# Decoder layer on one core: gate products ahead of the fourth key block, and LayerNorm's channel sums partly on VectorE

**Trace summary.** One profiled execution on the slowest core, in us unless ns is written; L12 is line 12 of the kernel. 1 busy time (PEld: TensorE's weight loads), 2 busy tenths in 40 slices (PEclk: granted clock), 3 DMA queues, 4 the chain that ended last, 5 costly groups with the idle time before them and its releaser, 6 DMA issues.

```text
span 1243.5 us, 14380 instructions
## 1 busy us (share of the span) xinstructions
PE 1161.0 (93%) x5560; PEld 569.9 (46%) x5560; DVE 331.2 (27%) x799; ACT 183.6 (15%) x357; POOL 44.2 (4%) x86
## 2 busy tenths in 40 slices
PE   8999999998999999999989898989898989999896
PEld 6887888687343343334333333423232323333332
DVE  3795522615212122021212121221202021212113
ACT  3114212303010111111010101011010101010102
POOL 4100001200000000000000000000000000000000
PEclk9999999888899999999999999999999999999999
DMA  9389333994899999999999999999999999999993
GB/s 301 99 273 302 114 127 120 327 420 173 335 427 427 428 429 427 427 429 427 427 428 428 428 428 428 428 428 429 427 428 427 428 428 428 428 428 429 426 426 151
DMA packets 65577, 457.45 MB, mean 368 GB/s; under 512 B 5491, under 2 KB 34379, under 8 KB 40837
## 3 DMA queue, kind: packets, MB, share of 16 engines
q1 hardware_dynamic: 62576, 452.00, 88.5%
q10 hardware_dynamic: 1117, 3.04, 0.7%
q0 software_dynamic: 1856, 2.02, 0.6%
HBM read 453.71 MB, written 3.81 MB: 368 GB/s over the span
## 4 chain that ended last, share of the span: by engine, by line
DMA 48%; PE 45%; DVE 4%; ACT 1%; issue 1%; ACTq 0%; SPq 0%; POOL 0%; DVEq 0%
DMA ring<-in_w_e 47%; PE ps L1625 17%; PE ps L1320 12%; PE ps L1644 5%; PE ps L1339 3%; DVE ring L1009 2%; PE ps L1601 1%; PE ps L1592 1%; PE ps L1546 1%; PE ps L1267 1%; PE ps L1505 1%; PE ps L1256 1%; PE ps L1261 0%; PE ps L1634 0%; PE ps L1454 0%
## 5 line engine op out<-in xcount | busy, mean ns | idle before, releaser
L1625 PE MATMUL ps<-ring,mixed 128*64 128x512 f32 x1536 | 346.8, 596 | 39.6 <-DMA ring<-in_w_e 38.5
L1644 PE MATMUL ps<-ring,mixed 128*64 128x512 f32 x1024 | 229.2, 600 | 0.7 <-issue 0.7
L1625 PEld LDWEIGHTS ps<-ring,mixed 128*64 128x64 f32 x1536 | 105.1, 137 | 265.6 <-issue 182.8
L1161 DVE TENSOR_SCALAR mixed<-ps 128x512 f32<-128x512 f32 x32 | 22.1, 691 | 592.4 <-PE ps L1625 592.4
L1644 PEld LDWEIGHTS ps<-ring,mixed 128*64 128x64 f32 x1024 | 71.6, 138 | 156.2 <-issue 144.0
L733 ACT ACTIVATE mixed<-mixed 128x512 f32<-128x512 f32 x32 | 20.2, 630 | 521.6 <-DVE mixed L1161 521.6
L1601 PEld LDWEIGHTS ps<-mixed 128*128 128x128 f32 x512 | 64.9, 202 | 25.8 <-issue 24.3
L1601 PE MATMUL ps<-mixed 128*128 128x128 f32 x512 | 70.8, 294 | 1.3 <-ACT rstd L715 1.3
L743 ACT ACTIVATE mixed<-ps 64x512 f32<-64x512 f32 x64 | 37.8, 591 | 228.7 <-PE ps L1644 228.3
L1625 PE MATMUL ps<-mixed 128*64 128x512 f32 x256 | 58.2, 596 | 9.3 <-DMA mixed<-in_w_e 9.3
L1320 PE MATMUL ps<-mixed,ring 128*128 128x264 f32 x256 | 60.4, 401 | 0.3 <-ACT mixed L686 0.3
(11 more groups left out here) (305 smaller groups left out, 801.8 us busy)
## 6 DMA issues: line engine op xcount, KB each, us to landing
ring<-in_w_e SPq DMA_DIRECT2D x160, 2048.0 KB, 23.4
low<-in_w_e SPq DMA_DIRECT2D x15, 2048.0 KB, 27.5
mixed<-in_w_e SPq DMA_DIRECT2D x15, 2048.0 KB, 31.8
ring<-in_w_in SPq DMA_DIRECT2D x8, 1024.0 KB, 15.3
ring<-in_cache_mem_k SPq DMA_DIRECT2D x8, 1024.0 KB, 4.9
ring<-in_cache_mem_v SPq DMA_DIRECT2D x8, 1024.0 KB, 8.4
ring<-in_w_k SPq DMA_DIRECT2D x4, 1024.0 KB, 8.8
ring<-in_w_v SPq DMA_DIRECT2D x4, 1024.0 KB, 12.4
```

The lines of the kernel that those rows point to most:

```text
L1161: dve.tensor_scalar(g1, ps[0][:, :], LIMIT, None, ALU.min).then_inc(S["g_clamped"], 1)
L1625: m = pe.matmul(ps[gu][CAP * i:CAP * i + CAP, :], xeT[:, k, CAP * e2:CAP * e2 + CAP], w[:, D * gu + 512 * i:D * gu + 512 * i + 512], start ...
L1644: m = pe.matmul(ps[3][CAP * i:CAP * i + CAP, :], hTv[:, k % 4, CAP * (k // 4):CAP * (k // 4) + CAP], ring[:, s, D * (k % 2) + 512 * i:D * ...
```

**Timings so far.**

- time, median of 3: 1244.38 us (1243.95 to 1244.68)
- span of the profiled execution: 1243.5 us
- PE busy, whole span: 1161.0 us (93%)
- DVE busy: 331.2 us (27%)
- ACT busy: 183.6 us (15%)
- DMA, mean over the span: 368 GB/s
- stretch 83.7 to 138.6 us: PE, DVE, ACT busy: 52.64, 39.56, 20.75 us of 54.90
- granted TensorE clock in this stretch: 1.00
- DMA share in this stretch: 0.77
- stretch 460 to 1240 us: DMA share: 0.98, at 418 GB/s

**Reference program.**

```python
r = sigmoid(xc @ w_a + b_a)          # gate products, 64 columns a head
i = sigmoid(xc @ w_x + b_x)
log_a = -LRU_C * r * softplus(-lam)
a = exp(log_a)
u = sqrt(-expm1(2.0 * log_a)) * (i * xc)
h_t = a_t * h_{t-1} + u_t            # over the tokens
y_lru = hs * gelu(zg)
gc = causal_dwconv(cf_buf, za * sigmoid(zb))
y_cf = silu(layer_norm(gc, g_cf_ln, b_cf_ln))   # over 512 channels
y = concatenate([y_lru, y_cf]) @ w_out
k = rms_norm(mem) @ w_k              # 256 x 1024, also an output
v = rms_norm(mem) @ w_v
```

**Modification.**

- TensorE: three key blocks, then the gate products, the first channel sum, the fourth key block, and the four groups of key transposes with the second channel sum between the second and the third of them. Before, it was four key blocks, transposes, gates, first sum, fifth block (of values), second sum.
- Channel sums: VectorE adds the four tiles of 128 channels into one, in two instructions, and TensorE multiplies that one tile by the matrix of ones, in place of four tiles.
- ScalarE: the square of GELU goes ahead of the key copies and its tanh behind the gates' tanh; the copy of the fourth key block, the store of the keys and the copies of the transposed keys go behind the square of LayerNorm's variance.
- VectorE: the centering of LayerNorm goes ahead of GELU's last product.
- Elsewhere several semaphores of one chain each are merged into one that counts; the order there stays.

```diff
 @@ ScalarE
-            for j in range(4):
-                keep_kv(j, kvtok)
-            act.wait_ge(S["kv_kept"], 4)
-            act.dma_start(outs["mem_k"][0, 0]..., kvtok).then_inc(S["kv_stored"], 16)
             act.wait_ge(S["in_kept"], 12)
             act.activation(uv, zg, ACT.Square).then_inc(S["gelu_chain"], 1)
-            for j in range(4):
-                act.wait_ge(S["kt_turned"], j + 1)
-                act.activation(kT[:, 2 * j:2 * j + 2, :], ps[6 + j % 2]..., ACT.Copy).then_inc(S["kt_ready"], 1)
-            act.wait_ge(S["gelu_chain"], 3)
-            act.activation(uv, uv, ACT.Tanh, scale=GELU_C).then_inc(S["gelu_chain"], 1)
+            for j in range(3):
+                keep_kv(j, kvtok)
 ...
+            act.wait_ge(S["gelu_chain"], 3)
+            act.activation(uv, uv, ACT.Tanh, scale=GELU_C).then_inc(S["gelu_chain"], 1)
             act.wait_ge(S["gate_tanh"], 4)
 ...
-            act.wait_ge(S["mu_chain"], 2)
+            act.wait_ge(S["mu_chain"], 4)
             act.activation(gc, za, ACT.Square).then_inc(S["mu_chain"], 1)
+            keep_kv(3, kvtok)
+            act.wait_ge(S["kv_kept"], 4)
+            act.dma_start(outs["mem_k"][0, 0]..., kvtok).then_inc(S["kv_stored"], 16)
+            for j in range(4):
+                act.wait_ge(S["kt_turned"], j + 1)
+                act.activation(kT[:, 2 * j:2 * j + 2, :], ps[6 + j % 2]..., ACT.Copy).then_inc(S["kt_ready"], 1)
+            act.wait_ge(S["mu_chain"], 8)
+            act.activation(rstd[:, :], ps[5][:, 0:TOK], ACT.Sqrt, ...).then_inc(S["ln_chain"], 1)
             act.wait_ge(S["kv_stored"], 16)
             keep_kv(4, kvtok)
-            act.wait_ge(S["mu_chain"], 4)
-            act.activation(rstd[:, :], ps[5][:, 0:TOK], ACT.Sqrt, ...).then_inc(S["ln_chain"], 1)
 @@ VectorE
+            def add_channels(n):
+                dve.tensor_tensor(sq[:, 0:2, :], gc[:, 0:2, :], gc[:, 2:4, :], ALU.add).then_inc(S["mu_chain"], 1)
+                dve.wait_ge(S["mu_chain"], n + 1)
+                dve.tensor_tensor(sq[:, 2, :], sq[:, 0, :], sq[:, 1, :], ALU.add).then_inc(S["mu_chain"], 1)
+            dve.wait_ge(S["cf_tap"], 4 * CW)
+            dve.wait_ge(S["cf_smp"], 1)
+            dve.wait_ge(S["freed"], freed_after(START["in"] + 7))
+            add_channels(0)
             dve.wait_ge(S["gelu_chain"], 1)
 ...
+            dve.wait_ge(S["mu_chain"], 3)
+            dve.scalar_tensor_tensor(out=za, in0=ps[5]..., scalar=-1.0 / LRU, in1=gc, ...).then_inc(S["mu_chain"], 1)
             dve.wait_ge(S["gelu_chain"], 4)
             dve.scalar_tensor_tensor(out=zg, in0=uv, scalar=1.0, in1=zg, ...).then_inc(S["gelu_chain"], 1)
-            dve.wait_ge(S["mu_chain"], 1)
-            dve.scalar_tensor_tensor(out=za, in0=ps[5]..., scalar=-1.0 / LRU, in1=gc, ...).then_inc(S["mu_chain"], 1)
 ...
             dve.scalar_tensor_tensor(out=uv, in0=tr, scalar=0.5, in1=ti, ...).then_inc(S["u_ready"], 1)
+            dve.wait_ge(S["mu_chain"], 5)
+            add_channels(5)
             dve.wait_ge(S["u_ready"], 1)
 @@ TensorE
             pe.wait_ge(S["mem_ready"], KD)
-            for j in range(4):
+            def channel_sum():
+                pe.matmul(ps[5][:, 0:TOK], ones[:, :], sq[:, 2, :], start=True, stop=True).then_inc(S["mu_chain"], 1)
+            for j in range(3):
                 if j >= 2:
                     pe.wait_ge(S["kv_kept"], j - 1)
                 kv(j)
-            (the key transposes, as below)
             (the gate products, unchanged)
-            for c in range(LC):
-                m = pe.matmul(ps[5][:, 0:TOK], ones[:, :], gc[:, c, :], start=(c == 0), stop=(c == LC - 1))
-            m.then_inc(S["mu_chain"], 1)
+            pe.wait_ge(S["mu_chain"], 2)
+            channel_sum()
+            pe.wait_ge(S["kv_kept"], 2)
+            kv(3)
+            pe.wait_ge(S["kv_kept"], 4)
+            for j in range(4):
+                if j == 2:
+                    pe.wait_ge(S["mu_chain"], 7)
+                    channel_sum()
+                if j >= 2:
+                    pe.wait_ge(S["kt_ready"], j - 1)
+                (four transposes of kvtok into ps[6 + j % 2])
+                m.then_inc(S["kt_turned"], 1)
             pe.wait_ge(S["kt_ready"], 4)
             kv(4)
-            pe.wait_ge(S["mu_chain"], 3)
-            for c in range(LC):
-                m = pe.matmul(ps[5][:, 0:TOK], ones[:, :], gc[:, c, :], start=(c == 0), stop=(c == LC - 1))
-            m.then_inc(S["mu_chain"], 1)
             pe.wait_ge(S["kv_kept"], 5)
```

More of the change, by code:

```diff
@@ L268, in build @@
         filled = [sem(f"filled{i}") for i in range(RING)]
-        names = """x_loaded xb_loaded gain_loaded gain_turned gain_ready za_kept xs_ready iota_chain par_loaded h0_loaded mem_loaded cc_loaded lc_loaded gate_loaded router_loaded
+        names = """x_loaded xb_loaded gain_loaded gain_chain za_kept xs_ready iota_chain par_loaded h0_loaded mem_loaded cc_loaded lc_loaded gate_loaded router_loaded
         low_filled high_filled consts zeroed ident_ready pick_ready freed kc_freed
@@ L278, in build @@
         out_done res_added q_done q_kept score_done mx_ready p_exp p_scaled pt_turned pt_kept pv_done pv_kept
-        qs_turned qs_kept qrow_loaded qb_ready s_turned s_chain sp_turned sp_kept spv_done osb_kept picked spv_kept
+        qs_turned qs_kept qrow_loaded qb_ready s_chain spv_done osb_kept pick_chain
         o_done tok_squared tok_rooted tm_turned tokr_kept xnt_kept logit_done lg_zeroed lg_ready idx_ready eq_ready gate_chain rank_chain block_chain nblk_ready v0_ready ge_ready mask_ready rank_done
@@ L535, in _ @@
             act.activation(unused, eps[:, 0:1], ACT.Sqrt)
-            act.wait_ge(S["gain_ready"], 1)
+            act.wait_ge(S["gain_chain"], 2)
             for k in range(KD):
@@ L580, in keep_kv @@
                                ACT.Copy).then_inc(S["kv_kept"], 1)
-            for j in range(4):
-                keep_kv(j, kvtok)
-            act.wait_ge(S["kv_kept"], 4)
-            act.dma_start(outs["mem_k"][0, 0].rearrange("(t p) h d -> p t (h d)", p=P), kvtok).then_inc(S["kv_stored"], 16)
             act.wait_ge(S["in_kept"], 12)
             act.activation(uv, zg, ACT.Square).then_inc(S["gelu_chain"], 1)
-            for j in range(4):
-                act.wait_ge(S["kt_turned"], j + 1)
-                act.activation(kT[:, 2 * j:2 * j + 2, :], ps[6 + j % 2][:, :].rearrange("p (t c) -> p t c", t=2),
-                               ACT.Copy).then_inc(S["kt_ready"], 1)
-            act.wait_ge(S["gelu_chain"], 3)
-            act.activation(uv, uv, ACT.Tanh, scale=GELU_C).then_inc(S["gelu_chain"], 1)
+            for j in range(3):
+                keep_kv(j, kvtok)
             act.wait_ge(S["sp_ready"], 1)
@@ L611, in _ @@
             act.activation(tr, tr, ACT.Sqrt).then_inc(S["t_ready"], 1)
-            act.wait_ge(S["mu_chain"], 2)
+            act.wait_ge(S["mu_chain"], 4)
             act.activation(gc, za, ACT.Square).then_inc(S["mu_chain"], 1)
+            keep_kv(3, kvtok)
+            act.wait_ge(S["kv_kept"], 4)
+            act.dma_start(outs["mem_k"][0, 0].rearrange("(t p) h d -> p t (h d)", p=P), kvtok).then_inc(S["kv_stored"], 16)
+            for j in range(4):
+                act.wait_ge(S["kt_turned"], j + 1)
+                act.activation(kT[:, 2 * j:2 * j + 2, :], ps[6 + j % 2][:, :].rearrange("p (t c) -> p t c", t=2),
+                               ACT.Copy).then_inc(S["kt_ready"], 1)
+            act.wait_ge(S["mu_chain"], 8)
+            act.activation(rstd[:, :], ps[5][:, 0:TOK], ACT.Sqrt, bias=eps[:, 0:1], scale=1.0 / LRU).then_inc(S["ln_chain"], 1)
             act.wait_ge(S["kv_stored"], 16)
             keep_kv(4, kvtok)
-            act.wait_ge(S["mu_chain"], 4)
-            act.activation(rstd[:, :], ps[5][:, 0:TOK], ACT.Sqrt, bias=eps[:, 0:1], scale=1.0 / LRU).then_inc(S["ln_chain"], 1)
             act.wait_ge(S["yn_ready"], 1)
@@ L674, in _ @@
             keep_head(1)
-            act.wait_ge(S["s_chain"], 1)
+            act.wait_ge(S["s_chain"], 2)
             act.activation(psS[0:32, :], ps[6][0:32, 0:256], ACT.Exp, bias=smx[0:32, :], accum_out=ssum[0:32, :]).then_inc(S["s_chain"], 1)
             keep_head(2)
-            act.wait_ge(S["sp_turned"], 1)
-            act.activation(psT, ps[7][:, 0:64].rearrange("p (m c) -> p m c", m=2), ACT.Copy).then_inc(S["sp_kept"], 1)
+            act.wait_ge(S["s_chain"], 6)
+            act.activation(psT, ps[7][:, 0:64].rearrange("p (m c) -> p m c", m=2), ACT.Copy).then_inc(S["s_chain"], 1)
             for i in range(2):
@@ L684, in _ @@
             keep_head(3)
-            act.wait_ge(S["picked"], 1)
-            act.activation(oT[:, :, SEQ:TOK], ps[0][:, 0:64].rearrange("p (c b) -> p c b", b=NB), ACT.Copy).then_inc(S["spv_kept"], 1)
+            act.wait_ge(S["pick_chain"], 1)
+            act.activation(oT[:, :, SEQ:TOK], ps[0][:, 0:64].rearrange("p (c b) -> p c b", b=NB), ACT.Copy).then_inc(S["pick_chain"], 1)
```

(46 more changed lines are left out.)

**Effect.** About level: a run takes 0.34% more time than it did.

| | before | changed |
|---|---|---|
| time, median (lowest to highest, runs) | 1244.43 us (1242.95 to 1244.68, 6) | 1248.43 us (1247.15 to 1249.43, 6) |
| ratio, 95% interval | | 1.0034 (1.0024 to 1.0044) |
| span of the profiled execution | 1243.5 us | 1245.5 us |
| mean granted TensorE clock, profiled execution | 0.984 | 0.981 |

What follows compares the result with a forecast made beforehand. TensorE was taken to set the pace in the edited stretch; 2.9 us saved by the two sums was spent on copies no longer covered, net -0.1 us, giving 1244.2 us, 8 in 10 between 1242.2 and 1246.0.

Steps and rivals of the forecast that it cites:

- a shift in the edited stretch would reach the end almost whole: From first key block to output projection TensorE sets the pace, idle some 2.3 us, so shifts there carry to the end.
- The channel sums: In LayerNorm, each sum shrinks from four products (1.94 us) to one, saving about 1.45 us twice, 2.9 us.
- The wait for the fourth key block's copy: Behind key block four, TensorE idles 2.7 us because ScalarE copies that block only after the gate chain and the square.
- the wait for the fifth block's copy: Behind the fifth block, TensorE waits 0.7 us for its copy, a gap the second sum used to fill.
- a late store of the keys: Key store landing at 133 instead of 127.5 us delays the fifth copy: about 1248 us; chance of slower 0.12.
- The edited stretch: First key block to output projection: ends at 138.5 us against 138.63 before, as copy waits use up the savings.
- The gate products: On TensorE after the third key block and ahead of the first sum: predicted to take 4.1 us.
- the wait of 0.6 us ahead of them: Third key block ends near 104.5 us, but the gates need VectorE's sample sum, ready at 105.05 us: 0.6 us.

**Why the prediction was wrong.**

**The main cause.** The change makes the kernel 4.0 us slower (1248.43 against 1244.43 us) not in the stretch that it edits, which became 1.26 us shorter, but because TensorE's clock falls at other moments, and for longer, in work that it leaves alone. In the traces the same 64 products of values for the single-token samples, 100 us behind the edited stretch, took 8.86 us in place of 7.07, with the granted clock from 239 to 244 us at 0.55 in place of 1.00 (0.50 is 1.2 GHz, 1.00 is 2.4 GHz). Ahead of the edited stretch, between 60 and 84 us, the same work took 1.58 us longer, with the clock from 60 to 76 us at 0.79 in place of 0.89. With TensorE kept busy ahead of the value products (one-column products widened to 128 columns, and four more in the wait behind) they took 7.07 us again and the changed kernel 1243.06 us, 5.4 us less; the same edit won 2.2 us in the kernel before. So keeping the clock up at that one place removes 2.9 of the 4.0 us of difference. The other 1.1 us is less certain: in the traces of the two kernels with this edit the difference of 1.0 us arises in the second output projection, 31.76 against 30.43 us, at a clock of 0.76 against 0.88 from 250 to 264 us, but without the edit that projection was not slower in the changed kernel.

**The step that failed** was that a shift in the edited stretch would reach the end almost whole, which took every product behind it at a fixed price. The expert layer does pass on what reaches it: the span minus the start of the first expert products was 934.1 us before and 934.4 after. But between the edited stretch and that start lie some 170 us in which TensorE's clock falls several times. With the kernel before delayed by 1.3 us ahead of the output projection, and nothing else changed, the time rose 3.9 us (1247.97 us). The range allowed for waits and for nothing of this, though the page of the kernel before showed a granted clock of eight tenths in the four slices from 218 to 342 us.

**Where it was right.** The channel sums shrank as said, from 1.94 us to about 0.5 each (0.45 and 0.55 us from their start to that of the next product). The wait for the fourth key block's copy was put at 2.7 us and measured 2.61; the wait for the fifth block's copy 0.7, measured 0.75. The way to slower that was named, a late store of the keys, did not happen: it landed in 4.9 us, faster than the 7.9 us before. That its price, about 1248 us, lies close to the measured time is chance.

**Sizes that were off.** The edited stretch was forecast to end at 138.5 us and ended at 138.03; from the first key block on it was 1.26 us shorter, not about as long. The gate products took 3.6 us, not 4.1, and the wait of 0.6 us ahead of them did not come: VectorE's sum for the samples, which they need, was ready near 104.1 us in this trace, 0.9 us earlier than before, while the third key block ended 0.6 us later. Neither is the change's doing as far as is seen: both engines were 0.9 us early from 21 us on (a reciprocal of VectorE's at 21.46 against 22.38 us), and TensorE then lost 1.58 us to its clock. In the kernel with the new order and the old sums the wait came, 0.85 us.

**The parts.** To shorten the stretch, the two halves of the change need each other. With the order alone the output projection started at 140.17 us (138.63 before), because the four-product sum delays the gate chain; with the sums alone at 140.55 us, mostly because TensorE then waits 2.56 us for VectorE's additions, and its clock falls right behind that wait. The order alone took 1248.98 us, in runs of two kinds (1244.56 to 1245.02 and 1248.96 to 1250.34 us), and the sums alone 1248.01 us. The merged semaphores did nothing (1244.09 us alone).

**What stays open.** The traced execution of the changed kernel took 1247.15 us, 1.3 us under its median; where the others lose that is not seen, and the mean granted clock does not tell, as it was 0.981 in this one and 0.981 or 0.982 in the others. Between the two kernels it does differ, 0.981 and 0.982 against 0.984 to 0.988 in the runs of the kernel before: 0.004 over 1245 us, if TensorE sets the pace, is an estimate of 5 us. Why the changed kernel's clock first falls near 66 us in its trace, and the kernel before's near 68 us, with the same instructions in front of both, was not found; the traces of neither half of the change show it. Nor was it found what sets the moments behind the edited stretch: a delay of 1.3 us put the value products at half clock (9.12 us), while the order alone, 1.5 us late at the output projection, left them at 7.07 us in its trace.

**What to carry to other kernels.**

A shift of a microsecond in one stage can cost several where a later stage lets TensorE's clock fall (1.3 us cost 3.9 us here), so before small gains are added up, look at the granted clock of each stretch behind the edit, and price the products there at both levels. Where narrow products and a wait stand ahead of dense ones, widening them and filling the wait can pay more than the edit itself: here it took the kernel before from 1244.12 to 1241.94 us. When a kernel's own runs differ by several microseconds, compare their mean granted clocks before looking for a wait.

**What was not expected of the hardware.**

- The clock fell while TensorE counted as busy throughout: from 229 to 233 us the kernel before was busy 4.00 of 4.00 us with products of one column and weight loads, at a granted clock of 0.87 on its way to 0.5. Widened to 128 columns the same 32 instructions took 3.73 us in place of 3.63 (the changed kernel's, at full clock), and with four products behind them the clock stayed at 1.00 to 250 us. In the changed kernel's trace the one-column products themselves ran at 1.00 and the clock fell in the wait behind them, so they do not always bring the fall.
- One program can take two times: the changed order with the old sums ran in 1244.56 to 1245.02 us at a mean granted clock of 0.987 and in 1248.96 to 1250.34 us at 0.980 to 0.983, with the same instructions in the same order.
- The Trainium skill, in "TensorE: Matmul & The Clock Gate", Part 1, says that the engine runs at one of two clocks by its recent activity, and that the watch over this activity does not start anew with a kernel. The traces agree as far as they go: between 60 and 76 us, with the same instructions in front, the granted clock was 0.89 before and 0.79 after. Moments that differ freely from run to run are not what the repeats show, though: the mean clock was 0.981 or 0.982 in all six runs of the changed kernel.
